# Top-k selection of two of three token tiles moved into the recurrence, and the low halves of weight panels computed without a wait on VectorE

**Profile.** How to read it: one execution, slowest core, us unless ns; L and a number is a source line. 1 busy time by engine, 2 the same in 40 slices (tenths; PEclk the granted TensorE clock), 3 DMA queues, 4 the chain that set the end, 5 groups by cost and what they waited for, 6 DMA issues and landing times.

```text
span 2626.2 us, 30111 instructions
## 1 busy us (share of the span) xinstructions
PE 2546.5 (97%) x12440; PEld 2080.5 (79%) x12440; DVE 1150.1 (44%) x1975; ACT 994.0 (38%) x1130; POOL 1087.2 (41%) x816
## 2 busy tenths in 40 slices
PE   7999999999999999998999999999999899999998
PEld 5887778878888787885788888888888578888887
DVE  6352353365423466878434111133687843411112
ACT  4523533343323454653434222235455343422220
POOL 4433434544545443332264444444323226444442
PEclk9999999999999999999999999999999999999999
DMA  4222222232222322221122222333221112222222
GB/s 160 80 81 68 93 65 82 96 96 96 96 97 92 90 91 80 78 65 49 60 89 92 97 96 96 98 95 97 82 76 61 53 51 94 96 97 96 96 96 80
DMA packets 209011, 226.81 MB, mean 86 GB/s; under 512 B 4481, under 2 KB 198235, under 8 KB 208747
## 3 DMA queue, kind: packets, MB, share of 16 engines
q1 hardware_dynamic: 208368, 224.74, 26.9%
q10 hardware_dynamic: 507, 0.15, 0.0%
HBM read 217.01 MB, written 2.10 MB: 83 GB/s over the span
## 4 chain that ended last, share of the span: by engine, by line
PE 80%; DVE 12%; ACT 4%; DMA 2%; issue 1%; SPq 1%; POOL 0%; DVEq 0%; ACTq 0%
PE psum L483 72%; DVE score L2026 1%; DVE top L2024 1%; ACT wh L1008 1%; PE psum L631 1%; DMA raw<-in_w_in 1%; DVE ul L1905 1%; DVE tmp L1847 1%; DVE attT L1716 1%; PE psum L772 1%; PE psum L760 1%; PE psum L610 1%; DVE merged L1928 1%; DVE normed L1659 1%; PE psum L749 1%
## 5 line engine op out<-in xcount | busy, mean ns | idle before, releaser
L1572 POOL TENSOR_TENSOR wl<-raw,wh 128x512 fp32r<-128x512 f32 x812 | 1087.0, 1372 | 1513.6 <-ACT wh L1008 1407.8
L483 PE MATMUL psum<-uh,wh 128*128 128x512 f32 x2016 | 801.4, 398 | 12.0 <-DVE ul L1905 4.4
L483 PE MATMUL psum<-uh,wl 128*128 128x512 f32 x2016 | 787.1, 390 | 0.0
L483 PE MATMUL psum<-ul,wh 128*128 128x512 f32 x2016 | 786.8, 390 | 0.0
L1008 ACT CAST wh<-raw 128x2048 fp32r<-128x2048 f32 (+1 forms) x206 | 387.1, 1881 | 300.7 <-DMA raw<-in_w_ffn_out 118.5
L483 PEld LDWEIGHTS psum<-uh,wh 128*128 128x128 f32 x2016 | 379.6, 188 | 99.4 <-issue 11.8
L483 PEld LDWEIGHTS psum<-uh,wl 128*128 128x128 f32 x2016 | 379.4, 188 | 80.9
L483 PEld LDWEIGHTS psum<-ul,wh 128*128 128x128 f32 x2016 | 379.9, 188 | 78.5 <-issue 2.9
L483 PE MATMUL psum<-fh,wh 128*128 128x512 f32 x528 | 205.4, 389 | 0.0
L483 PE MATMUL psum<-fl,wh 128*128 128x512 f32 x528 | 205.4, 389 | 0.0
L483 PE MATMUL psum<-fh,wl 128*128 128x512 f32 x528 | 205.4, 389 | 0.0
(11 more groups left out here) (342 smaller groups left out, 3280.9 us busy)
## 6 DMA issues: line engine op xcount, KB each, us to landing
raw<-in_w_in SPq DMA_DIRECT2D x78, 1024.0 KB, 5.3
raw<-in_w_ffn_in SPq DMA_DIRECT2D x44, 1024.0 KB, 5.0
raw<-in_w_up SPq DMA_DIRECT2D x22, 1024.0 KB, 5.1
raw<-in_w_ffn_out SPq DMA_DIRECT2D x16, 1024.0 KB, 5.1
raw<-in_w_down SPq DMA_DIRECT2D x8, 1024.0 KB, 5.1
raw<-in_w_out SPq DMA_DIRECT2D x8, 1024.0 KB, 5.1
raw<-in_w_ffn_out SPq DMA_DIRECT2D x8, 768.0 KB, 4.3
raw<-in_w_o SPq DMA_DIRECT2D x4, 1024.0 KB, 5.2
```

The source lines that it names most:

```text
L483: ins = mm(dst, x, y, start=first and i == 0, stop=last and i == len(todo) - 1)
L1572: ins = nc.gpsimd.tensor_tensor(wl[p % 3][:, w], raw[p % 3][:, w], wh[p % 3][:, w].bitcast(F32), ALU.subtract)
```

**Timings so far.**

| | before |
|---|---|
| time, median of 3 runs | 2633.2 us (2631.64 to 2635.05) |
| profiled execution: its time, its span | 2628.33 us, 2626.2 us |
| mean granted TensorE clock | 0.997 of full speed |
| TensorE (PE) busy | 2546.5 us, 97% |
| TensorE weight loads (PEld) busy | 2080.5 us, 79% |
| VectorE (DVE) busy | 1150.1 us, 44% |
| POOL busy | 1087.2 us, 41% |
| ScalarE (ACT) busy | 994.0 us, 38% |
| the chain that ended last | PE 80%, DVE 12%, ACT 4%, DMA 2% |

**Computes.**

```python
def dsa_attention(q, k, v, qi, ki, wi):
    ...
    rel = jax.nn.relu(jnp.einsum('bqhd,bsd->bqhs', qib.astype(jnp.float32), ki32))
    score = jnp.einsum('bqh,bqhs->bqs', wib.astype(jnp.float32), rel)
    score = jnp.where(visible[None], score, -jnp.inf)
    _, idx = lax.top_k(score, topk)
    ...
    p = jax.nn.softmax(logits, axis=-1)
...
def hgrn2_chunked(q, k, v, log_f):
    """S_t = diag(f_t) S_{t-1} + k_t v_t^T, o_t = S_t^T q_t, chunkwise."""
...
def second_block(...):
    for l in range(DEPTH_2):
        h = rmsnorm_2(x, norm_mix[l])
        proj = h @ w_in[l]
        ...
        y_attn = dsa_attention(aq, ak, av, iq, ik, iw)
        ...
        merged = jax.nn.sigmoid(ga) * (y_attn @ w_proj_attn[l]) + jax.nn.sigmoid(gb) * (y_hgrn @ w_proj_hgrn[l])
        x = x + merged @ w_out[l]
        ...
        x = x + (jax.nn.silu(g) * u) @ w_ffn_out[l]
```

**Patch.**

- The indexer's scores of tile 1 are taken earlier: TensorE forms them after the first of four query and key projections in the recurrence (`index_near`), ScalarE rectifies them into a new buffer `keys1`, and VectorE's 16 rounds for tile 1 stand at the start of units 3 to 7 (4, 3, 3, 3, 3 rounds), ahead of the wait for the unit's decays.
- Tile 2 takes the places that tile 1 had at the end of the recurrence (8 and 8 rounds). Its mask is written in `indexed_post` (`admit`).
- Tile 3 takes the five rounds in `indexed_post`; its other eleven rounds lie in the first eleven steps of attention. Its scores are formed in `indexed_post` too, no longer in attention.
- `hold` is gone: in both recurrences (that of the first block too) POOL subtracts as soon as the cast is done.

```diff
-SELECT_CORE, SELECT_POST = (8, 8), 5
+SELECT_UNIT, SELECT_CORE, SELECT_POST = (0, 0, 0, 4, 3, 3, 3, 3), (8, 8), 5
-SELECT_LATE = ((NT - 1) * TOPK // 8 - sum(SELECT_CORE) - SELECT_POST, (NT - 1) * AH // 2 - 1)
+SELECT_LATE = (TOPK // 8 - SELECT_POST, (NT - 1) * AH // 2 - 1)
...
+        keys1 = at("keys1", 65, [P, 2, T])
...
-        scores = [score1[:], score2[:], score3[:]]
+        scores = [score1[:], tmp[3][:, 0, 0:3 * P], score3[:]]
...
-                index(2)
+                index(NT - 1)
...
-                if indexed:
-                    index(NT - 1)
...
+                    if j == 0:
+                        pe.wait_ge(S.rope_done, t.up(S.rope_done))
+                        t.up(S.rope_done, 4)
+                        index_near()
                     yield
                 yield from project_tokens()
-                index(1)
+                index(2)
...
-                    if n.hold:
-                        low_after[p] = (S.lev_ready, n.hold)
...
+                    if j == 0:
+                        src = next_pair()
+                        act.wait_ge(S.pair_full, n.q)
+                        fn(keys1[:], src, ACT.Relu).then_inc(pair_free[(n.q - 1) % 2], 1)
...
-                rectify(1, 0)
-                rectify(1, 1)
+                rectify(2, 0)
+                rectify(2, 1)
...
+                act.wait_ge(S.i_scored, t.up(S.i_scored))
...
                     take_on(side, core_steps(total, u, 0))
+                    take_on(selection, SELECT_UNIT[u])
                     dve.wait_ge(S.dec_done, t.up(S.dec_done, 2))
...
+                admit(2, S.i_scored)
                 gate_heads(0, g, True, tmp[0][:])
                 next_pair()
-                score_keys(2)
+                score_keys(NT - 1)
                 take_on(selection, SELECT_POST)
...
-                    if selection and i == 0:
-                        score_keys(NT - 1)
...
+                    if j == 0:
+                        score_keys(1)
...
-                score_keys(1)
+                score_keys(2)
```

More of the change, by code:

```diff
@@ L183, in __init__ @@
         self.bare = 0
-        self.hold = None
 def weight_panels(a):
@@ L252 @@
 SIDE_SPARSE = (2, [4] * NT)
-SELECT_CORE, SELECT_POST = (8, 8), 5
+SELECT_UNIT, SELECT_CORE, SELECT_POST = (0, 0, 0, 4, 3, 3, 3, 3), (8, 8), 5
 HEAD_PAIRS = [(m, p) for m in range(NT) for p in range(AH // 2)]
-SELECT_LATE = ((NT - 1) * TOPK // 8 - sum(SELECT_CORE) - SELECT_POST, (NT - 1) * AH // 2 - 1)
+SELECT_LATE = (TOPK // 8 - SELECT_POST, (NT - 1) * AH // 2 - 1)
+assert sum(SELECT_UNIT) == sum(SELECT_CORE) == TOPK // 8
 assert sum(SIDE_POST_1) + SIDE_WINDOW[0] + sum(SIDE_WINDOW[1]) == 2 * MERGE_STEPS
@@ L348, in build_program @@
         gaT = at("gaT", 63, [RANK, T])
+        keys1 = at("keys1", 65, [P, 2, T])
         def index_tiles(m):
             if m == 1:
-                return [tmp[3][:].rearrange("p a (b t) -> p (a b) t", b=2)[:, 2 * j:2 * j + 2, :] for j in range(2)]
-            return [(rectified[0] if m == 2 else tmp[3])[:, :, 0:(m + 1) * P], rectified[1][:, :, 0:(m + 1) * P]]
+                return [keys1[:, :, 2 * P * j:2 * P * (j + 1)] for j in range(2)]
+            return [(tmp[j] if m == 2 else rectified[j])[:, :, 0:(m + 1) * P] for j in range(2)]
         sq = at("sq", 49, [P, MC, T])
@@ L368, in build_program @@
         score1 = nc.alloc_sbuf_tensor_at("score1", [P, 2 * P], F32, offset=walpha_at)
-        score2 = at("score2", 40, [P, 3 * P])
         score3 = at("score3", 16, [P, 4 * P])
-        scores = [score1[:], score2[:], score3[:]]
+        scores = [score1[:], tmp[3][:, 0, 0:3 * P], score3[:]]
         hidden = at("hidden", 48, [P, P])
@@ L739, in indexed_post, with attention @@
                 pe.wait_ge(S.g_mean, t.up(S.g_mean, 2))
-            def attention(q, kof, vof, blocks, side, first_steps, side_steps, indexed=False):
+            def attention(q, kof, vof, blocks, side, first_steps, side_steps):
                 def qk(i):
@@ L805, in index, with index_near @@
                     ins.then_inc(S.pair_full, 1)
+            def index_near():
+                dst = new_pair()
+                for j in range(2):
+                    for i in range(2):
+                        half = slice(HD * i, HD * (i + 1))
+                        ins = mm(dst[:, i, 2 * P * j:2 * P * (j + 1)], iq[half, j, P:2 * P], ik[half, 0:2 * P],
+                                 start=True, stop=True)
+                ins.then_inc(S.pair_full, 1)
             def merge(b):
@@ L937, in _ @@
                           lambda h, b: av[:, b, HD * h:HD * (h + 1)], lambda m: (0, m + 1),
-                          side, *SIDE_SPARSE, True)
+                          side, *SIDE_SPARSE)
                 finish(merge(2))
@@ L1144, in core @@
                 for u in range(CORE_UNITS):
-                    n.hold = t.up(S.lev_ready, LEVELS)
                     for i in range(2):
@@ L1156, in core @@
                     nc.scalar.copy(kdt[:], X[0][:, 0:2 * P].rearrange("p (h f) -> p h f", h=2)).then_inc(S.kdt_done, 1)
-                    n.hold = None
                     take_on(side, core_steps(total, u, 2) + core_steps(total, u, 3))
-                    if u + 1 < CORE_UNITS:
-                        n.hold = t.at["lev_ready"] + LEVELS
                     take_on(side, core_steps(total, u, 4))
@@ L1171, in core_chunked @@
                 for u in range(CORE_UNITS):
-                    n.hold = t.up(S.lev_ready, 2)
                     act.wait_ge(S.sums_done, t.up(S.sums_done))
@@ L1181, in core_chunked @@
                     nc.scalar.copy(kdt[:], X[0][:, 0:2 * P].rearrange("p (h f) -> p h f", h=2)).then_inc(S.kdt_done, 1)
-                    n.hold = None
                     take_on(side, core_steps(total, u, 2) + core_steps(total, u, 3))
-                    if u + 1 < CORE_UNITS:
-                        n.hold = t.at["lev_ready"] + 2
                     take_on(side, core_steps(total, u, 4))
@@ L1250, in indexed_post @@
                 silu_gate(silu1[:], cast=False)
-                rectify(2, 0, cast=False)
+                rectify(NT - 1, 0, cast=False)
                 high_branch(0)
-                rectify(2, 1, cast=False)
+                rectify(NT - 1, 1, cast=False)
                 act.wait_ge(S.out_read, t.up(S.out_read))
@@ L1290, in attention @@
                 take_on(side, first_steps)
-                if not sink:
-                    rectify(NT - 1, 0)
-                    rectify(NT - 1, 1)
                 for i, (m, p) in enumerate(HEAD_PAIRS):
@@ L1672, in shadow, with core @@
                     yield
-            def core(scale, side, total):
+            def core(scale, side, total, selection):
                 v.memset(attT[:], 0.0).then_inc(S.dve_chain, 1)
@@ L2005, in score_keys @@
                 for j in range(2):
-                    next_pair()
+                    if m > 1 or j == 0:
+                        next_pair()
                     dve.wait_ge(pair_free[(n.q - 1) % 2], (n.q - 1) // 2 + 1)
@@ L2009, in score_keys @@
                         r, wt = index_tiles(m)[j][:, i, :], iw[:, m, 2 * j + i:2 * j + i + 1]
-                        signal = S.i_scored if m == 1 and i + j == 2 else S.dve_chain
+                        signal = S.i_scored if m == 2 and i + j == 2 else S.dve_chain
                         if i + j == 0:
@@ L2027, in select, with admit @@
                     dve.wait_ge(S.dve_chain, t.up(S.dve_chain))
-                    if r == TOPK // 8 - 1:
-                        v.tensor_scalar(selected(m), sc, TAKEN / 3, -NEG, ALU.is_gt, ALU.mult).then_inc(S.dve_chain, 1)
-                        dve.wait_ge(S.dve_chain, t.up(S.dve_chain))
+                    if r == TOPK // 8 - 1 and m != 2:
+                        admit(m, S.dve_chain)
                     yield
+            def admit(m, signal):
+                v.tensor_scalar(selected(m), scores[m - 1], TAKEN / 3, -NEG, ALU.is_gt, ALU.mult).then_inc(signal, 1)
+                dve.wait_ge(signal, t.up(signal))
             def select_all():
@@ L2136, in side_core_2 @@
                     yield
-                    yield from wait_steps(2)
+                    yield
+                    if j == 0:
+                        score_keys(1)
+                    yield
                     cosines(j)
@@ L2325, in _ @@
                 selection = select_all()
-                core(1.0, side_core_2(l, selection), SIDE_CORE_2)
+                core(1.0, side_core_2(l, selection), SIDE_CORE_2, selection)
                 side = merge(early, first=True)
```

**Predicted.** VectorE was taken to bound attention in the two sparse layers, with TensorE limiting the gain. Attention's 15 us less the recurrence's 4, times two layers, gave 22 us less: 2611 us, with 2592 to 2632 holding it 8 times in 10.

**After the run.** Run time went up by 0.72%.

The changed kernel takes 2650.99 us (median of 4 runs, 2645.97 to 2657.35), against 2632.77 us of the kernel before on the same occasions: a ratio of 1.0072, with a 95% interval of 1.006 to 1.0084. It is slower by 18 us, or 0.7%.

What follows compares the result with a forecast made beforehand.

Steps and rivals of the forecast that it cites:

- to zero on balance: Recurrence: without POOL's wait its subtractions overlap VectorE's multiplications; the net effect was set to zero.
- the right row: Profile row for the recurrence: eight POOL subtractions took 14.01 us and VectorE's seven instructions 12.75, cited for overlap stretching both.
- Attention: Sparse layers' attention: about 23 us of VectorE work leaves; TensorE becomes the limit first, so 15 us gained per layer.
- The recurrence: Sparse layers' recurrence: takes on about 22 us of selection work; most should fit ahead of the decays' wait, 4 us charged per layer.
- The free 2.6 us of 20: Recurrence: VectorE has 2.6 us of 20 free while TensorE is full at 20.00 of 20.
- the gain of 22 us: Whole kernel: 2 x (15 - 4) = 22 us less, taking the second layer as the first.
- The strongest way to the other side: Recurrence lacks room for 22 us, POOL's overlap stretches engines; per layer 16 lost, 10 given back: 2645 us; slower 0.15.

**Why the prediction was wrong.**

**The main cause.** The kernel became slower because POOL no longer waits for VectorE's multiplications. With the wait taken out of the old kernel alone it took 2656.8 us against 2631.7, 25.1 us more; with the new selection alone, the wait kept, it took 2628.0 us, 3.7 us less. The two together give +21.4 us, and the whole change measured +18.2, which the intervals, of 2.5 to 4 us to either side, allow. In the trace of the changed kernel 18 multiplications of a unit's decays that met POOL subtractions took 1.35 to 1.39 us instead of 0.28 and four larger ones 1.11 to 1.48 instead of 0.42. These 22 add 23.1 us of VectorE time in the first two of the eight units of each layer's recurrence, which became 24.6 us longer in the two layers together. The first block's recurrence, where the wait was dropped too, lost another 6.7 us. With the wait put back in those first two units alone the kernel took 2635.3 us.

**The step that failed** is the one that set POOL's dropped wait "to zero on balance". The prediction had the right row in hand, eight subtractions stretched to 14.01 us beside seven VectorE instructions that took 12.75, but read it as a mild stretch of both engines. What it left out is that the cost went by the instruction and not by the element: beside POOL a multiplication of 128x128 elements went from 0.28 to 1.35 us, and those of the seven that had both operands in SBUF, of 128x1024 elements, took 2.3 us where such an instruction takes 1.23 away from POOL: about 1.1 us more for either. So a unit's row of sixteen short ones has more to lose than seven long ones. The Trainium skill has a rule that fits this in "SBUF — State Buffer", section "Who interferes with whom": VectorE instructions with two inputs in SBUF share a port with those of GpSimd (POOL) that read SBUF, and whoever comes first holds it for the whole instruction. The trace agrees: 0.28 us alone, 1.35 us beside a subtraction of 1.28 us. That one POOL subtraction waited instead (2.05 us) where VectorE was already in the middle of such a row fits it too. The runs show the turns and their price; that a port is what forces them, no run here shows by itself.

**The clock.** In the changed kernel's trace TensorE is granted its lower level, 1.2 GHz, for 54.6 us (leaving out the idle end of the run), against 13.7 us in that of the kernel before. In the second unit of layer 0 it fell after 5 us in which TensorE was busy for 2.8, and stayed low for 13.65 us. A fall near the end of that unit also stands in the traces of the kernel before and of both kernels with POOL's wait put back, but there it lasted 3.4 us; with the wait taken out of the old kernel it lasted 10.2. So it is the long stretch at the lower clock, not the fall, that came with the missing wait. How the lengthening divides between the waits and the lower clock was not measured.

**Attention: right.** It was forecast to give 15 us per layer and gave 13.7 and 13.8 us; VectorE's busy time there fell from 77.9 us in 104.3 to 55.3 in 90.6.

**The recurrence: a term too small.** Of some 22 us of work moved in per layer the prediction let all but 4 us fit. VectorE's busy time in units 2 to 7 of layer 0 rose by 16.6 us, from 102.4 to 119.0 (eight of tile 2's sixteen rounds run only behind the last unit, where eight of tile 1's ran before), and those units became in the two layers 9.7 and 10.4 us longer; with POOL's wait kept, 10.7 and 11.9 us, against the 4 that were charged. The free 2.6 us of 20 were read from one stretch and taken as free everywhere. In unit 6 VectorE was idle for only 2.3 of 23.0 us before the change, and the unit grew to 27.2 us. So even with POOL's wait kept, the gain of 22 us shrank to 3.7.

**The strongest way to the other side** that the prediction named had both parts, no room in the recurrence and POOL's overlap, and its time of 2645 us came near. The mechanism was right and was given too small a chance; that the time came near is partly luck, since its errors partly offset. It had 16 us per layer lost in the recurrence and 10 given back by attention; the traces show 22.6 and 22.0 lost and 13.7 and 13.8 given back, and 6.7 us lost in the first block, which it left out.

**What to carry to other kernels.**

A wait that seems to idle one engine may be there to keep two engines apart: before it is dropped, look up which VectorE instructions POOL will then meet, and count them, since here each short one that met POOL was charged about a whole POOL instruction. Work that leaves a stage bound by VectorE should go where VectorE idles in that very unit, not where it idles on average. A change with two parts is best timed as two: here one was worth -3.7 us and the other +25.1.

**What the runs showed of the hardware.**

- VectorE and POOL took turns instruction by instruction where VectorE had two operands in SBUF: multiplications of 128x128 took 0.28 us alone and 1.35 us beside POOL's 128x512 subtractions. The extra was 0.9 to 1.1 us at larger sizes too: 0.62 to 1.53 us at 128x384 (scores), 1.23 to 2.32 at 128x1024. Some instructions with one such operand took a turn as well: the first multiplication of tile 2's scores (TENSOR_SCALAR, 128x384) took 1.43 us behind a POOL subtraction in the changed kernel's trace, and 0.42 alone in the kernel before. The selection's instructions did not: MAX8 and MATCH_REPLACE8 on 512 keys took at most 0.70 and 0.68 us, beside POOL (16 rounds in the changed kernel's trace) or not. Nor did the masked copies that read PSUM (in the trace of the kernel before each of their forms, of 0.30 or 0.45 us, has the same mean beside POOL and alone to within 0.004 us). So the selection rounds themselves ran beside POOL at no cost to VectorE.
- TensorE's granted clock fell to its lower level with no long pause: before the fall at 1025 us in the changed kernel, the two units so far had seen waits of 2.2 us at most. These windows of that kernel, of the fall itself (columns as above), show the busy share before it and the clock after:

```profile
1020.00:1025.00 5.00, 2.79 (x15) 1.94 (x13) 3.63 (x5) 2.91 (x6) 4.72 (x4) 1.00 1.04 294
1025.00:1030.00 5.00, 2.23 (x8) 1.86 (x8) 5.00 (x7) 0.84 (x1) 4.69 (x5) 0.53 0.01 2
1030.00:1035.00 5.00, 4.62 (x21) 4.44 (x21) 4.89 (x12) 0.00 (x0) 1.09 (x1) 0.50 0.00 0
```

What stood before the fall were several short waits close together, and the lower clock outlasted them: in the third window TensorE is busy for 4.62 of 5 us at half speed.
